# Gate products in two rounded parts, and rows made by a short product and a trip through DRAM

**Trace summary.** One profiled execution on the slowest core, in us unless ns is written; L12 is line 12 of the kernel. 1 busy time (PEld: TensorE's weight loads), 2 busy tenths in 40 slices (PEclk: granted clock), 3 DMA queues, 4 the chain that ended last, 5 costly groups with the idle time before them and its releaser, 6 DMA issues.

```text
span 382.5 us, 5419 instructions; the slowest of 8 cores (380.1 to 382.5 us)
## 1 busy us (share of the span) xinstructions
PE 369.6 (97%) x2132; PEld 284.7 (74%) x2132; DVE 250.5 (65%) x453; ACT 167.5 (44%) x193; POOL 1.1 (0%) x13
## 2 busy tenths in 40 slices
PE   8999899999999999999999899999999999999992
PEld 8644445557575766767676778999999999999772
DVE  1677899005679597887879599641258852097863
ACT  4446318420573809266372868801151101062751
POOL 1000000000000000000000000000000000000000
PEclk9999999999999999999999999999999999999998
DMA  7999999996197997949994967399949999999201
GB/s 191 307 332 328 334 298 335 335 332 215 42 272 249 217 315 170 314 130 296 332 308 163 275 216 223 109 250 320 267 111 313 331 326 347 326 314 315 84 0 55
DMA packets 27528, 95.62 MB, mean 250 GB/s; under 512 B 3056, under 2 KB 4208, under 8 KB 27504
## 3 DMA queue, kind: packets, MB, share of 16 engines
q1 hardware_dynamic: 27504, 95.29, 80.0%
HBM read 94.75 MB, written 0.52 MB: 249 GB/s over the span
## 4 chain that ended last, share of the span: by engine, by line
PE 81%; DVE 6%; DMA 5%; SPq 5%; ACT 1%; issue 1%; ACTq 0%
PE psum L1016 21%; PE psum L984 18%; PE psum L1088 8%; PE psum L1129 8%; PE psum L1138 7%; PE psum L996 7%; DMA h<-in_x 5%; PE psum L1152 4%; SPq L357 3%; DVE ring L615 2%; PE psum L1171 2%; PE psum L1170 2%; PE psum L1169 2%; DVE h L644 2%; PE psum L962 1%; SPq L359 1%
## 5 line engine op out<-in xcount | busy, mean ns | idle before, releaser
L1016 PEld LDWEIGHTS psum<-h,ring 128*128 128x128 f32 x640 | 82.7, 190 | 17.2 <-issue 15.3
L1016 PE MATMUL psum<-h,ring 128*128 128x143 f32 (+1 forms) x640 | 83.8, 286 | 1.1 <-ACT bufs L471 1.1
L984 PE MATMUL psum<-h,xr 128*128 128x512 f32 x160 | 74.3, 593 | 0.1
L615 DVE SCALAR_TENSOR_TENSOR ring<-ring,c_row 128x1024 f32<-128x1024 f32 x48 | 56.5, 1219 | 4.5 <-DMA ring<-in_mod_first 4.2
L984 PEld LDWEIGHTS psum<-h,xr 128*128 128x128 f32 x160 | 28.5, 190 | 25.6 <-issue 25.6
L943 PE MATMUL psum<-h,w_first 128*128 128x512 f32 x96 | 41.8, 593 | 0.0
L943 PEld LDWEIGHTS psum<-h,w_first 128*128 128x128 f32 x96 | 18.1, 190 | 22.1 <-issue 21.3
L1088 PE MATMUL psum<-y,ring 128*128 128x143 f32 x256 | 32.3, 284 | 0.0
L1088 PEld LDWEIGHTS psum<-y,ring 128*128 128x128 f32 x256 | 31.8, 189 | 0.0
L675 DVE SCALAR_TENSOR_TENSOR bufs<-bufs,params 128x1024 f32<-128x1024 f32 x24 | 30.7, 1281 | 0.6
L1129 PE MATMUL psum<-H,ring 128*128 128x143 f32 (+3 forms) x256 | 30.1, 279 | 0.7 <-ACT H L527 0.7
(11 more groups left out here) (137 smaller groups left out, 420.5 us busy)
## 6 DMA issues: line engine op xcount, KB each, us to landing
ring<-in_tok SPq DMA_DIRECT2D x40, 512.0 KB, 15.1
ring<-in_mod_late SPq DMA_DIRECT2D x32, 512.0 KB, 9.2
ring<-in_out SPq DMA_DIRECT2D x32, 512.0 KB, 12.8
ring<-in_mod_first SPq DMA_DIRECT2D x16, 512.0 KB, 18.8
ring<-in_pv SPq DMA_DIRECT2D x16, 512.0 KB, 6.7
ring<-in_pg SPq DMA_DIRECT2D x16, 512.0 KB, 11.3
h<-in_x SPq DMA_DIRECT2D x8, 512.0 KB, 17.7
ring<-in_grp SPq DMA_DIRECT2D x8, 512.0 KB, 15.9
```

The source lines that it names most:

```text
L615: nc.vector.scalar_tensor_tensor(out=slot(unit), in0=slot(unit), scalar=1.0, in1=c_row[:, :], op0=ALU.mult, op1=ALU.mult, accum_out=mods[: ...
L984: ins_ = nc.tensor.matmul(psum[:, REST_BANK[i > 0] + half, :], xr[:, i % XR_SLOTS, k * P:(k + 1) * P], h[:, k, cols], start=k == 0, stop=k ...
L1016: ins_ = nc.tensor.matmul(psum[:, bank, 0:n], slot(unit)[:, k * P:(k + 1) * P], h[:, k, S - n:], start=k == 0, stop=k == KB - 1)
```

**Old kernel.**

| what | value |
|---|---|
| time of the profiled execution | 384.32 us |
| its span, slowest core | 382.5 us |
| TensorE busy | 369.6 us, 97% |
| VectorE, ScalarE busy | 250.5 us (65%), 167.5 us (44%) |
| DMA | 95.62 MB, mean 250 GB/s |
| chain of waits, share of TensorE | 81% |
| TensorE's granted clock, 0 to 345 us | 1.00 |
| wait of the squares' sums (L1039) for VectorE | 1.7 us, once |
| wait ahead of the shares (L962) for VectorE's L636 | 0.62 us, once |
| wait of a token product (L1016) for ScalarE's L471 | 1.1 us, once |
| one modulation unit on VectorE (L615) | 1219 ns |
| one unit's rounding on ScalarE (L547), its rest on VectorE (L882) | 1058 ns, 1223 ns |
| from 212.78 us to 242.32 us, TensorE in the chain | two iterations without head steps |

**Reference program.**

```python
def rg_lru(x, w_a, b_a, w_x, b_x, lam):        # gates: one 128x128 block per head
    r = sigmoid(einsum('bshi,hij->bshj', xh, w_a) + b_a)
    i = sigmoid(einsum('bshi,hij->bshj', xh, w_x) + b_x)
    log_a = -LRU_C * r * softplus(-lam)
    a, mult = exp(log_a), sqrt(-expm1(2.0 * log_a))
    return scan(a, mult * (i * x))             # h_t = a_t h_{t-1} + u_t

def even_mixer(h, ...):
    xa, ga, gb_post, gc_pre, v, gb = split(h @ w_in)
    ya = rg_lru(causal_dwconv(xa, conv_w, conv_b), w_a, b_a, w_x, b_x, lam)
    yb = gb_post * causal_dwconv(gc_pre * v, sc_conv_w)
    return concat([ya * silu(ga), yb * silu(gb)]) @ w_out

def reference(...):
    for layer in (0, 1):                       # even_mixer, then the pooling mixer
        shift, scale, gate = split(silu(c) @ mod_w[layer] + mod_b[layer])
        h = rmsnorm(x, norm_g[layer]) * (1.0 + scale) + shift
        x = x + gate * mixer(h)
    return rmsnorm(x, final_g)
```

**Modification.**

1. The gate products run in three passes of rounded operands. ScalarE writes `xc_hi` and `g_hi`, VectorE the differences `xc_lo` and `g_lo`; TensorE adds hi·hi, lo·hi and hi·lo in place of one float32 product. The weights of head j + 1 are rounded in iteration j behind `SIGA`.
2. The constants that the shift adds to heads 0 to 2 no longer come from 24 small products (`first_shares`), but from three units `xa_cols` on VectorE, against a row of the shift. That row and layer 1's row of the gate are made by a product with the identity (`turn`), a copy, a write of 4 KB into DRAM, and a read of it to all partitions. `spread(1)` and its eight diagonals go.
3. `sums_of_squares`, `spread` and what follows stand one head later in `first_heads`.
4. The ring has 18 slots in place of 21. Modulation units go three to each iteration in place of four to each of the first six. Those of iterations 6 and 7 are used after the last recurrence.
5. The token products of iterations 6 and 7 take their banks in another order.

```diff
--- before.py
+++ after.py
@@ -31,7 +31,7 @@
 QUARTERS = 4
-RING = 21
+RING = 18
 XR_SLOTS = 3
@@ -42,11 +42,10 @@
-LATE_AT = {j: range(4 * min(j, 6), 4 * min(j + 1, 6)) for j in range(HEADS)}
+LATE_AT = {j: range(3 * j, 3 * (j + 1)) for j in range(HEADS)}
 REST = HEADS - AHEADS
 XA_SLOTS = 4
 SLOTS = 5
-SHARES = 8
 AHEAD_STEPS = 2
@@ -76,7 +75,7 @@
-    units = [("mod_first", k) for k in range(2 * KB)]
+    units = [("mod_first", k) for k in range(2 * KB)] + [("xa_cols", i) for i in range(AHEADS)]
     for j in range(HEADS):
@@ -99,7 +98,7 @@
     TOKEN_OPS = [(kind, j) for j in range(HEADS) for kind in KINDS]
-    TBANK = {op: 6 + n % 2 if op[1] < HEADS - 2 else (6, 7, 0, 1)[n % 4] for n, op in enumerate(TOKEN_OPS)}
+    TBANK = {op: 6 + n % 2 if op[1] < HEADS - 2 else (6, 7, 0, 1)[(n + 2) % 4] for n, op in enumerate(TOKEN_OPS)}
     LAST_IN = {}
@@ -148,6 +147,10 @@
         raw_g = sb("raw_g", [P, G_SLOTS, 2 * P])
+        g_hi = sb("g_hi", [P, 2, 2 * P], F32R)
+        g_lo = sb("g_lo", [P, 2, 2 * P], F32R)
+        xc_hi = sb("xc_hi", [P, S], F32R)
+        xc_lo = sb("xc_lo", [P, S], F32R)
         GC = sb("GC", [P, ZN])
@@ -177,6 +180,7 @@
         psum = ctx.enter_context(nc.psum_tensor("psum", [P, 8, HALF], F32))
+        turned = [nc.dram_tensor(f"turned{n}", [D], F32, kind="Internal").ap() for n in range(2)]
...
@@ -328,6 +341,12 @@
             return {"gc": gc_kept, "v": z_ready, "ga": ga_done, "gbp": scg_ready, "gb": gb_done}[kind], n + 1
+
+        def blocks_in(n):
+            return turned[n].rearrange("(k p) -> k p", p=P)
+
+        def row_of(n):
+            return turned[n].rearrange("(a n) -> a n", a=1).broadcast_to([P, D])
...
@@ -436,19 +450,29 @@
               .then_inc(sd0_ready, 1)
-            keep_row(rstd_row, 0)
-
+            act.wait_ge(row_full, 1)
+            nc.scalar.activation(rstd_row[:, :], banks(6), ACT.Copy).then_inc(row_kept, 1)
+
+            def send_turned(n, done):
+
+                act.wait_ge(turned_full, n + 1)
+                nc.scalar.activation(GC[0:KB, 0:P], psum[0:KB, 7, 0:P], ACT.Copy).then_inc(turned_kept, 1)
+                act.wait_ge(turned_kept, n + 1)
+                act.dma_start(blocks_in(n), GC[0:KB, 0:P]).then_inc(done, 16)
+
+            act.wait_ge(shift_ready, 1)
             for k in range(KB):
                 act.wait_ge(normed, k + 1)
-                act.wait_ge(shift_ready, 1)
+                if k == 2:
+                    send_turned(0, shift_out)
                 nc.scalar.activation(h[:, k, :], h[:, k, :], ACT.Identity, bias=shift[:, 0, k:k + 1])\
                   .then_inc(h_ready, 1)
-
-            act.wait_ge(const_full, 1)
-            nc.scalar.activation(xa_const[:, :], psum[:, 0, 0:AHEADS * P:P], ACT.Copy).then_inc(const_kept, 1)
-            act.wait_ge(const_kept, 1)
+            act.wait_ge(shift_out, 16)
+            act.dma_start(gate_row[:, :], row_of(0)).then_inc(shift_row_in, 16)
+
             for i in range(AHEADS):
                 act.wait_ge(xa_kept, i + 1)
+                act.wait_ge(mod_used, 2 * KB + i + 1)
                 nc.scalar.activation(XA[i][:, LEAD:], XA[i][:, LEAD:], ACT.Identity, bias=xa_const[:, i:i + 1])\
@@ -462,6 +486,13 @@
+            def round_gates(i):
+
+                act.wait_ge(*gates_landed(i))
+                if i >= 2:
+                    act.wait_ge(i_full, i - 1)
+                nc.scalar.activation(g_hi[:, i % 2, :], raw_g[:, i % G_SLOTS, :], ACT.Copy).then_inc(g_hi_ready, 1)
+
             def keep_head(i):
@@ -474,14 +505,22 @@
+            round_gates(0)
+
             for j in range(HEADS):
                 for at in (0, 1):
                     if (j, at) in HEAD_ENDS:
                         keep_head(HEAD_ENDS[j, at])
+                act.wait_ge(tap_done, LEAD * (j + 1))
+                if j:
+                    act.wait_ge(i_full, j)
+                nc.scalar.activation(xc_hi[:, :], XC[j % 2], ACT.Copy).then_inc(xc_hi_ready, 1)
                 act.wait_ge(unit_full, FULL[tok("ga", j)])
                 if j:
                     act.wait_ge(ga_done, j)
                 nc.scalar.activation(SIGA[:, :], psum[:, TBANK["ga", j], 0:TN], ACT.Sigmoid).then_inc(siga_ready, 1)
+                if j + 1 < HEADS:
+                    round_gates(j + 1)
                 for at in (2, 3):
@@ -551,9 +590,16 @@
                 nc.scalar.activation(SIGG[:, n % 2, :], psum[:, n, :], ACT.Sigmoid).then_inc(sigg_ready, 1)
-                if n:
-                    round_weights(2 * n - 2)
-                    round_weights(2 * n - 1)
+                if n == 0:
+                    act.wait_ge(shift_out, 16)
+                    send_turned(1, gate1_out)
+                    continue
+                if n == 1:
+                    act.wait_ge(gate1_out, 16)
+                    act.wait_ge(ya_ready, HEADS)
+                    act.dma_start(gate_row[:, :], row_of(1)).then_inc(gate_row_in, 16)
+                round_weights(2 * n - 2)
+                round_weights(2 * n - 1)
...
@@ -660,6 +704,9 @@
                 bias = par("mod_b", 3 * KB * layer + KB * third, KB)
+                if part == len(MODS) - 1:
+                    nc.vector.tensor_tensor(place, mods[:, 2 + part, :], bias, ALU.add).then_inc(gate1_ready, 1)
+                    return
                 step(nc.vector.tensor_tensor(place, mods[:, 2 + part, :], bias, ALU.add))
@@ -686,6 +733,22 @@
                 step(nc.vector.tensor_tensor(starts_a, starts_a, mask("keep", CORES), ALU.mult))
+
+            def gate_rest(i):
+
+                dve.wait_ge(g_hi_ready, i + 1)
+                if i >= 2:
+                    dve.wait_ge(i_full, i - 1)
+                nc.vector.tensor_tensor(g_lo[:, i % 2, :], raw_g[:, i % G_SLOTS, :], g_hi[:, i % 2, :].bitcast(F32),
+                                        ALU.subtract).then_inc(g_lo_ready, 1)
+
+            def conv_rest(i):
+
+                dve.wait_ge(xc_hi_ready, i + 1)
+                if i:
+                    dve.wait_ge(i_full, i)
+                nc.vector.tensor_tensor(xc_lo[:, :], XC[i % 2], xc_hi[:, :].bitcast(F32), ALU.subtract)\
+                  .then_inc(xc_lo_ready, 1)
@@ -787,8 +850,17 @@
             keep_xa(2)
+            dve.wait_ge(shift_row_in, 16)
+            for i in range(AHEADS):
+                dve.wait_ge(*landed(("xa_cols", i)))
+                nc.vector.scalar_tensor_tensor(out=slot(("xa_cols", i)), in0=slot(("xa_cols", i)), scalar=1.0,
+                                               in1=gate_row[:, :], op0=ALU.mult, op1=ALU.mult,
+                                               accum_out=xa_const[:, i:i + 1]).then_inc(mod_used, 1)
+                mods_done[0] += 1
             dve.wait_ge(masks_in, 16)
             edges(0)
+
+            gate_rest(0)
@@ -803,6 +875,7 @@
                 short_conv(j)
+                conv_rest(j)
                 if j + 1 < HEADS:
@@ -813,13 +886,19 @@
                   .then_inc(scg_ready, 1)
-                for n in LATE_AT[j]:
-                    late_modulation(n)
+                if j + 1 < HEADS:
+                    gate_rest(j + 1)
+                if j < HEADS - 2:
+                    for n in LATE_AT[j]:
+                        late_modulation(n)
             gate_b(HEADS - 1)
             gated_input(HEADS - 1)
             restart(HEADS - 1)
             rooted(HEADS - 1)
             recur(HEADS - 1)
+            for j in range(HEADS - 2, HEADS):
+                for n in LATE_AT[j]:
+                    late_modulation(n)
@@ -874,7 +953,6 @@
                   .then_inc(dif_ready, 1)
-            diagonals(gate[:, 1, :])
@@ -900,7 +978,7 @@
                 weights_rest(n)
-            dve.wait_ge(row_kept, 2)
+            dve.wait_ge(gate_row_in, 16)
             dve.wait_ge(x1t_kept, 1)
@@ -944,26 +1022,17 @@
                         ins_.then_inc(xa_full, 1)
-                    if (k, head) == (KB - 3, 0):
+                    if (k, head) == (KB - 1, 1):
+                        pe.wait_ge(shift_ready, 1)
+                        pe.wait_ge(row_kept, 1)
+                        turn(shift[:, 0, :])
+                    if (k, head) == (KB - 3, 1):
                         sums_of_squares()
-                    if (k, head) == (KB - 2, 0):
+                    if (k, head) == (KB - 2, 1):
                         pe.wait_ge(sd0_ready, 1)
-                        spread(0)
+                        spread()
                 if k < KB - 1:
                     ins_.then_inc(first_used, 1)
-
-            def first_shares(part):
-
-                if not part:
-                    pe.wait_ge(shift_ready, 1)
-                    pe.wait_ge(xa_kept, 1)
-                for n in range(SHARES * part, SHARES * (part + 1)):
-                    k, i = divmod(n, AHEADS)
-                    ins_ = nc.tensor.matmul(psum[:, 0, i * P:(i + 1) * P], w_first[:, k, i * P:(i + 1) * P],
-                                            shift[:, 0, k:k + 1].broadcast_to([P, P]), start=n == 0,
```

(59 more changed lines are left out.)

**Effect.** New time over old: 1.0684, so slower.

The changed kernel takes 409.61 us (median of four runs, 409.06 to 410.67) against 383.12 us before; the ratio is 1.0684, with a 95% interval of 1.0667 to 1.0702. It is 26.5 us slower. The profiled execution took 410.06 us, with a span of 407.9 us on its slowest core.

What follows compares the result with a forecast made beforehand. The prediction took TensorE to set the time, with 81% of the chain of waits. From 383 us, 15 us go and 9 us come back, giving 377 us, 371 to 382 in 8 cases of 10.

Steps and rivals of the forecast that it cites:

- The release of the slots: Last two iterations' units free slots only after the last recurrence; the seventh `out0` unit needs one: 4 us lost.
- The smaller ring: Ring of load slots: layer 1's loads fall behind, perhaps by nothing that shows.
- The gate products: On TensorE, three rounded passes make a gate product 1.40 us instead of 1.72 us; sixteen save 5.1 us.
- The stall in iterations 6 and 7: TensorE waits for VectorE's `xc_lo`, ready 13 us behind the head before's last gate product: 1 and 3 us lost.
- The start: First heads: shares save 5.3 us, waits 0.6 and 1.7 us; DRAM trip delays the first convolution about 1 us.
- The prediction's way to the slow side: Row write and 512 KB read each land 10 us or more after issue, TensorE held 12 us more: 388 us.
- The late row and the order of banks: The late row, 1.7 us, becomes a small turn; new bank order covers 1.1 us of waiting ahead of iteration 6.

**Why the prediction was wrong.**

The changed kernel took 409.6 us, 26.5 us more than before, where 377 us was forecast. The main cause is the deferral of VectorE's last six modulation units behind the last recurrence. Loads go out in one order from one queue; the load of the seventh unit of layer 0's output weights (`out0`) needs the slot of such a deferred unit, so it and every load behind it stopped, once for 38.5 us. With the units of iterations 6 and 7 back in the loop, and nothing else, the changed kernel took 391.95 us in place of 409.61 us; the deferral alone, put into the kernel before with three units to an iteration, took it from 383.4 to 398.8 us. The Trainium skill, page "DMA: Bandwidth & Descriptors", section "Anatomy of one DMA — SWDGE (gpsimd) path", says that DMA engines do not wait on semaphores, and that a wait takes place on the issuing sequencer ahead of the dispatch. The trace agrees for SyncE's queue: the 38.5 us are SyncE's, and the DMA share was 0.04 for 32 us.

- **The release of the slots, forecast 4 us and no visible effect on layer 1.** This is the step that failed. The mechanism was named, but priced as one late load. It was a pause of all loads of some 32 us, with 22 us less DMA work than before, in a kernel whose DMA share stays at 0.99 from there on. The stretch of layer 0's output product came 7.4 us longer, and layer 1's output product began 12.6 us later still: 20 us in place of 4. With the units back in the loop 16.4 us of these 20 us went (7.4 and 9.0), and 3.6 us stayed. The pause does not hurt where it stands. In the run with the deferral alone TensorE worked through it, and stood idle for 10 us a hundred microseconds later.
- **The smaller ring, forecast as perhaps nothing.** Right for the ring alone: with 18 slots and nothing else the kernel before took 384.0 us, a ratio of 1.0017 (0.9998 to 1.0036).
- **The gate products, forecast 1.40 us in place of 1.72 us.** Right: 1.37 us. An iteration of the middle took 21.15 us in place of 21.80 us.
- **The stall in iterations 6 and 7, forecast 1 and 3 us.** The mechanism was right and the size too small: TensorE waited for the remainder `xc_lo` 2.85 us ahead of head 6's gate products and 3.09 us ahead of head 7's. The price of the lower clock was left out: behind each wait the granted clock fell to its lower level, 1.2 GHz, a pass took 0.43 us in place of 0.23 us, and each head's twelve passes took 4.42 us in place of 2.76 us. So the stretch grew by 6.8 us: 5.9 us of waiting and 3.3 us of lower clock, less 1.1 us for the order of banks and 1.3 us for the shorter gate products. With the split products alone in the kernel before (18 slots), 3.9 us were won in iterations 0 to 5 and 8.2 us lost in the last two, and it took 388.3 and 388.8 us. Put ahead of VectorE's other work, the remainder moved the wait from one head to the next and won nothing.
- **The start, forecast as 7.6 us won (shares 5.3, waits 0.6 and 1.7) for 1 us lost.** From the first product of heads 0 to 2 to the first head step 1.5 us were won (45.3 us against 46.8 us), and nothing from there to the first token product, 23.45 us against 23.39 us. That product then ran at the lower clock, 4.0 us from start to start in place of 2.0 us, which is most of what the iterations 0 to 5 won less than their gate products saved. The sum had the wrong wait: it priced a delay of the first convolution, and what waited was TensorE, for the bank of the first token product. The timeline of the kernel after (start and length in us; in brackets the idle time before an instruction and who ended it):

```profile
65.96 0.36 ACTq L471 DMA_DIRECT2D gate_row<-turned  x1
...
75.97 1.23 DVE L856 SCALAR_TENSOR_TENSOR ring<-ring,gate_row 128x1024 f32<-128x1024 f32 x1 [8.91 <-DMA gate_row<-turned]
...
77.30 3.44 ACT L476 ACTIVATE bufs<-bufs,xa_const 128x1024 f32<-128x1024 f32 x3 [10.20 <-DVE ring L856]
...
81.77 1.00 ACT L502 ACTIVATE bufs<-psum 128x1024 f32<-128x1024 f32 x1
...
82.83 3.51 PE L1087 MATMUL psum<-h,ring 128*128 128x145 f32 x13 [6.10 <-ACT bufs L502]
```

  The read of the row, in a full DMA stretch, took 10 us to land. ScalarE adds the constants of heads 0 to 2 only then, and copies head 3 out of its bank (L502) behind them, in its program's order; TensorE waited 6.1 us for that bank. The prediction's way to the slow side had named this path, with 10 us for the read and 12 us of delay. The small products put back, with the units in the loop, gave 392.1 us in one execution against 392.0 us, so the trade was even as far as one execution shows it, and the trip is no part of the main cause.
- **The late row and the order of banks, forecast 1.7 and 1.1 us won.** Both left the path, but layer 1's output product, without its 1.7 us row, still took 24.77 us against 24.37 us, since it began at the lower clock (0.43 us from pass to pass) behind a wait of 11.7 us.

Settled is the deferral's share: 15.4 us when it is put into the kernel before, 17.7 us when it is taken out of the changed one. Of the 8 us that stay without it the profile shows the places: iterations 6 and 7 are 7.7 us longer than before, the way from layer 1's first projection to its output product is 3.6 us longer, and some 3 us are won ahead of these.

Iterations 6 and 7: going back to float32 products won 4.4 us there and lost 4.1 us in the iterations before, so the total stayed at 392.35 us. Even so they took 3.2 us more than before, with a wait of 2.7 us ahead of head 7's gate products and the lower clock behind it. That VectorE's modulation units, now in these two iterations, cost this is argued from the trace of that run; a run with four to each of the first six iterations was not made.

Layer 1: with the units in the loop TensorE waited 2.9 us ahead of the output product, behind weights that came late, and why they did is open. The three units of the constants are not the reason, as 3.1 us stayed without them, and with 18 slots and the split products in the kernel before this stretch took the 72.7 us that it took before.

**What to carry to other kernels.**

Before work that frees a buffer is moved later, follow the queue that loads in order: find the first load that needs this buffer, and price the pause of all loads behind it, not the one load. Here the DMA share was 0.99 in the stretches that followed, so the pause could not be made up. Work given to an engine that is not the bottleneck is free only where its iteration has room; look at the shortest iteration, not at the mean. And price a new wait on TensorE with the lower clock that may stand behind it.

**What the runs showed of the hardware.**

The lower clock came behind short waits, but not behind each. After 2.85 us of idle TensorE ran its first passes at full rate and then fell to the lower level, in the middle of the work. The timeline of the run with the units back in the loop, and two of its windows, whose last three columns are granted clock, DMA share and GB/s:

```profile
221.95 0.47 PE L1062 MATMUL psum<-xc_hi,g_hi 128*128 128x512 f32 x1 [2.85 <-DVE xc_lo L750]
222.25 0.40 PE L1063 MATMUL psum<-xc_hi,g_lo 128*128 128x512 f32 x1
...
223.75 0.63 PE L1062 MATMUL psum<-xc_hi,g_hi 128*128 128x512 f32 x1
224.18 0.63 PE L1063 MATMUL psum<-xc_hi,g_lo 128*128 128x512 f32 x1
```

```profile
219.00:222.00 3.00, 0.15 (x2) 0.08 (x1) 2.90 (x7) 1.88 (x3) 0.00 (x0) 1.00 0.99 281
222.00:225.00 3.00, 3.00 (x9) 2.38 (x10) 2.97 (x3) 1.01 (x1) 0.00 (x0) 0.67 0.47 175
```

Pass to pass it is 0.23 us at 222.7 us and 0.43 us from 223.75 us on. So a wait of 2.85 us cost more than itself: the twelve passes took 4.36 us, from 221.95 to 226.31 us, where they take 2.76 us at full clock (two products of 1.37 to 1.39 us).

The same wait had different ends on the cores of one execution. With the split products alone in the kernel before, all eight cores waited 2.85 us ahead of head 6's gate products: on five the clock fell behind it, on three (cores 1, 3 and 7) it stayed at 1.00, and the twelve passes of core 1 took 2.85 us. With float32 products and the units in the loop it fell on seven of eight cores behind a wait of 2.7 us ahead of head 7's. With the small products put back it fell on three of eight cores behind the same 1.9 us. So one core's trace does not tell what such a wait costs; look at all eight.

The Trainium skill, page "TensorE: Matmul & The Clock Gate", section "Back-to-back issue gap", gives the isolated distance of two matmuls as their columns over 1.2 GHz cold, and over 2.4 GHz and 2.5 ns more warm. For 512 columns that is an estimate of 0.427 and 0.216 us; the trace agrees with the first (0.43 us) and shows 0.23 us for the second, and the measurement decides.

A read of 4 KB of DRAM to all partitions, 512 KB, issued by ScalarE while the DMA share was 0.97 (60 to 76 us), took 10.0 us from issue to first use (65.96 to 75.97 us).
